# Sums over later key blocks in the first attention: rows added in pairs, one TensorE pass instead of two

### Which function is being tuned?

```python
def stick_breaking_core(q, k, v):
    seq = q.shape[2]
    scale = q.shape[-1] ** -0.5
    ...
    for start in range(0, seq, QBLK):          # QBLK = 128
        end = start + QBLK
        z = jnp.einsum('bhtd,bhsd->bhts', qf[:, :, start:end], kf[:, :, :end]) * scale
        earlier = jnp.arange(end)[None, :] < jnp.arange(start, end)[:, None]
        log_keep = jnp.where(earlier, jax.nn.log_sigmoid(-z), 0.0)
        csum = jnp.cumsum(log_keep, axis=-1)
        log_w = jax.nn.log_sigmoid(z) + (csum[..., -1:] - csum)
        w = jnp.where(earlier, jnp.exp(log_w), 0.0)
        outs.append(jnp.einsum('bhts,bhsd->bhtd', w, vf[:, :, :end]))
```

### Which lines change?

The sums over later blocks no longer need both parts of the 128 rows. `every` is minus one everywhere, so the sum over 128 rows is the same if row r and row r + 64 are added first. ScalarE copies the 768 columns of `keep` that hold blocks 1 to 3 into `soft` with the two halves of the partitions exchanged; VectorE adds `keep` to them, so each half holds the same 64 sums, and accumulates the later blocks. ScalarE rounds all 128 rows into `later`, and VectorE overwrites the lower 64 rows with the remainder. One pass of `every` over `later` then sums the rounded part and the remainder. The pass pair for region 2 leaves `own_sums` and is one pass of `later_sums`. The first head's `later_sums` moves from ahead of the value transposes into the memory product after them, and in the last pair from step 4 to step 7. VectorE does the second head's `keep` before the first head's remainder.

```diff
-LATER0, LATER = REGION[1][0], 5 * P
+LATER0, LATER = REGION[3][0], 6 * P
...
-        later_hi = [at("later_hi0", [P, LATER], 26, F32R), at("later_hi1", [P, LATER], A0 + 56, F32R)]
-        later_lo = [at("later_lo0", [P, LATER], 28.5, F32R), at("later_lo1", [P, LATER], A0 + 58.5, F32R)]
+        later = [at("later0", [P, LATER], 26, F32R), at("later1", [P, LATER], A0 + 56, F32R)]
...
             def own_sums(g, h):
-                pe.wait_ge(sb_klo, 2 * g + (h + 1))
+                pe.wait_ge(sb_klo, 6 * g + (3 * h + 2))
...
-                o, n = REGION[2]
-                for part in (keep_hi, keep_lo):
-                    pe.matmul(scores(h)[:, o + P:o + n], every[:], part[h][:, REGION[3][0]:REGION[3][0] + P],
-                              start=False, stop=(part is keep_lo), skip_group_check=True)
 
             def later_sums(g, h):
                 pe.wait_ge(sb_llo, 2 * g + (h + 1))
-                for i in (1, 0):
+                for i in (2, 1, 0):
                     o, n = REGION[i]
                     ro, rn = REGION[i + 1]
-                    for part in (later_hi, later_lo):
-                        mm = pe.matmul(scores(h)[:, o + P:o + n], every[:], part[h][:, ro - LATER0:ro - LATER0 + rn],
-                                       start=False, stop=(part is later_lo), skip_group_check=True)
+                    mm = pe.matmul(scores(h)[:, o + P:o + n], every[:], later[h][:, ro - LATER0:ro - LATER0 + rn],
+                                   start=False, stop=True, skip_group_check=True)
                 mm.then_inc(sb_summed, 1)
...
                 own_sums(g, 0)
-                later_sums(g, 0)
                 turn_v(g)
...
-                mem_product(u + 2, 1, 0)
+                mem_product(u + 2, 1, 0, between={6: lambda: later_sums(g, 0)})
                 own_sums(g, 1)
...
-                  {2: lambda: turn_v(last), 4: lambda: (own_sums(last, 0), later_sums(last, 0)), 7: lambda: pe.wait_ge(sb_v, PAIRS),
+                  {2: lambda: turn_v(last), 4: lambda: own_sums(last, 0), 7: lambda: (pe.wait_ge(sb_v, PAIRS), later_sums(last, 0)),
                    9: lambda: own_sums(last, 1), 10: lambda: later_sums(last, 1), 12: lambda: pv(last, 2)}, evacuated=False)
...
+                def turned_over(h):
+                    act.wait_ge(sb_klo, 6 * g + (3 * h + 1))
+                    for d in range(2):
+                        ins = act.activation(soft[h][HB * d:HB * d + HB, 0:LATER], keep[HB - HB * d:P - HB * d, LATER0:SCORES], ACT.Copy)
+                    ins.then_inc(sb_ln, 1)
+
+                def later_rounded(h):
+                    act.wait_ge(sb_klo, 6 * g + (3 * h + 3))
+                    act.activation(later[h][:], soft[h][:, 0:LATER], ACT.Copy).then_inc(sb_ln, 1)
...
                     act.activation(soft[h][:], soft[h][:], ACT.Exp, scale=-1.0).then_inc(sb_ln, 1)
...
+                    if h:
+                        turned_over(0)
                     act.activation(soft[h][:], soft[h][:], ACT.Ln, bias=1.0).then_inc(sb_ln, 1)
...
                 split_hi(u + 3)
+                later_rounded(0)
                 if not last:
                     act.wait_ge(unit_done, u + CREDIT + 2)
                     act.activation(q_hi[:], ps[:, 1, :], ACT.Copy, scale=float(HD_A) ** -0.5)
                     take(q_sb[:], 1, u + CREDIT + 2, scale=float(HD_A) ** -0.5)
+                turned_over(1)
                 act.wait_ge(sb_summed, 2 * g + 1)
                 act.activation(soft[0][:], scores(0)[:, 0:SCORES], ACT.Exp).then_inc(sb_w, 1)
                 if not last:
                     take_mem(u + 2, 1, 0)
                     split_hi(u + 4)
+                later_rounded(1)
                 act.wait_ge(sb_summed, 2 * g + 2)
                 act.activation(soft[1][:], scores(1)[:, 0:SCORES], ACT.Exp).then_inc(sb_w, 1)
...
+                def kept(h):
+                    dve.wait_ge(sb_ln, 10 * g + (4 * h + 3))
+                    dve.scalar_tensor_tensor(out=keep[:], in0=scores(h)[:, 0:SCORES], scalar=0.0, in1=soft[h][:],
+                                             op0=ALU.max, op1=ALU.add).then_inc(sb_klo, 1)
+                    dve.wait_ge(sb_klo, 6 * g + (3 * h + 1))
                     link(dve.tensor_copy(keep_hi[h][:], keep[:]))
+                def kept_lo(h):
                     dve.tensor_tensor(keep_lo[h][:], keep[:], keep_hi[h][:].bitcast(F32), ALU.subtract).then_inc(sb_klo, 1)
...
+                def later_added(h):
+                    f = soft[h]
+                    f2, f1 = REGION[2][0] - LATER0, REGION[1][0] - LATER0
+                    dve.wait_ge(sb_ln, 10 * g + (3 * h + 6))
+                    link(dve.tensor_tensor(f[:, 0:LATER], f[:, 0:LATER], keep[:, LATER0:SCORES], ALU.add))
+                    link(dve.tensor_tensor(f[:, f2 + P:f2 + 2 * P], f[:, f2 + P:f2 + 2 * P], f[:, 0:P], ALU.add))
+                    dve.tensor_tensor(f[:, f1 + P:f1 + 3 * P], f[:, f1 + P:f1 + 3 * P], f[:, f2:f2 + 2 * P], ALU.add).then_inc(sb_klo, 1)
+
+                def later_lo(h):
+                    dve.wait_ge(sb_ln, 10 * g + (2 * h + 8))
+                    dve.tensor_tensor(later[h][HB:P, :], soft[h][HB:P, 0:LATER], later[h][HB:P, :].bitcast(F32),
                                       ALU.subtract).then_inc(sb_llo, 1)
...
+                kept(0)
+                kept_lo(0)
+                later_added(0)
+                if g == PAIRS - 1:
+                    v_taken(g)
+                dve.wait_ge(sb_klo, 6 * g + 3)
+                kept(1)
+                later_lo(0)
+                kept_lo(1)
+                if g < PAIRS - 1:
+                    v_taken(g)
+                later_added(1)
+                later_lo(1)
```

More of the change, by code:

```diff
@@ L1560, in pair @@
                     act.activation(soft[h][:], scores(h)[:, 0:SCORES], ACT.Abs).then_inc(sb_ln, 1)
-                    act.wait_ge(sb_ln, 3 * (2 * g + h) + 1)
+                    act.wait_ge(sb_ln, 10 * g + (3 * h + 1))
                     act.activation(soft[h][:], soft[h][:], ACT.Exp, scale=-1.0).then_inc(sb_ln, 1)
-                    act.wait_ge(sb_ln, 3 * (2 * g + h) + 2)
+                    act.wait_ge(sb_ln, 10 * g + (3 * h + 2))
+                    if h:
+                        turned_over(0)
                     act.activation(soft[h][:], soft[h][:], ACT.Ln, bias=1.0).then_inc(sb_ln, 1)
@@ L2469, in pair @@
                     link(dve.tensor_copy(keep_hi[h][:], keep[:]))
+                def kept_lo(h):
                     dve.tensor_tensor(keep_lo[h][:], keep[:], keep_hi[h][:].bitcast(F32), ALU.subtract).then_inc(sb_klo, 1)
[L2471 to L2480, removed]
-                                      ALU.subtract).then_inc(sb_llo, 1)
-                    dve.wait_ge(sb_llo, 2 * g + (h + 1))
+                def later_added(h):
[5 more added lines that the diff above has]
+                    dve.tensor_tensor(f[:, f1 + P:f1 + 3 * P], f[:, f1 + P:f1 + 3 * P], f[:, f2:f2 + 2 * P], ALU.add).then_inc(sb_klo, 1)
```

### What does the profiler show before the change?

How to read it: one execution, slowest core, us unless ns; L and a number is a source line. 1 busy time by engine, 2 the same in 40 slices (tenths; PEclk the granted TensorE clock), 3 DMA queues, 4 the chain that set the end, 5 groups by cost and what they waited for, 6 DMA issues and landing times.

```text
span 1409.9 us, 24659 instructions
## 1 busy us (share of the span) xinstructions
PE 1390.2 (99%) x9640; PEld 1170.1 (83%) x9640; DVE 788.6 (56%) x968; ACT 694.4 (49%) x1208; POOL 796.7 (57%) x601
## 2 busy tenths in 40 slices
PE   8999999999999999999999999999999999999998
PEld 6888888787889888888888887788878888999987
DVE  5566665547645434333545765634449756877732
ACT  6555555536446544444423368455554434444543
POOL 4444444357347666666656455964338864765782
PEclk9999999999999999999999999999999999999999
DMA  5222222222131222232333312200013322323232
GB/s 211 90 90 75 90 75 75 74 94 87 60 135 46 76 92 102 90 103 89 105 105 105 134 46 75 76 33 4 4 60 120 105 90 90 106 99 104 96 105 75
DMA packets 34222, 123.04 MB, mean 87 GB/s; under 512 B 3792, under 2 KB 4304, under 8 KB 34000
## 3 DMA queue, kind: packets, MB, share of 16 engines
q1 hardware_dynamic: 33408, 119.51, 24.9%
q10 hardware_dynamic: 720, 2.20, 0.4%
HBM read 119.59 MB, written 2.10 MB: 86 GB/s over the span
## 4 chain that ended last, share of the span: by engine, by line
PE 91%; DVE 5%; ACT 2%; POOL 1%; issue 1%; DMA 1%; SPq 0%; ACTq 0%; POOLq 0%; DVEq 0%
PE ps L578 16%; PE ps L580 16%; PE ps L579 16%; PE ps L1419 3%; PE ps L1421 3%; PE ps L1420 3%; PE ps L1356 2%; PE ps L1358 2%; PE ps L1357 2%; PE ps L1487 1%; PE ps L1488 1%; PE ps L1489 1%; PE ps L685 1%; PE ps L700 1%; PE ps L713 1%; PE ps L950 1%
## 5 line engine op out<-in xcount | busy, mean ns | idle before, releaser
L2206 POOL TENSOR_TENSOR w_lo<-stage,w_hi 128x512 fp32r<-128x512 f32 x378 | 552.2, 1485 | 402.6 <-ACT w_hi L1518 402.5
L578 PE MATMUL ps<-x_hi,w_lo 128*128 128x512 f32 x712 | 281.6, 396 | 0.0
L580 PE MATMUL ps<-x_hi,w_hi 128*128 128x512 f32 x712 | 277.5, 390 | 0.0
L579 PE MATMUL ps<-x_lo,w_hi 128*128 128x512 f32 x712 | 277.4, 390 | 0.0
L1518 ACT ACTIVATE w_hi<-stage 128x512 fp32r<-128x512 f32 x378 | 216.3, 622 | 50.7 <-DMA stage<-w 39.1
L578 PEld LDWEIGHTS ps<-x_hi,w_lo 128*128 128x128 f32 x712 | 133.7, 188 | 29.9 <-issue 1.4
L579 PEld LDWEIGHTS ps<-x_lo,w_hi 128*128 128x128 f32 x712 | 133.8, 188 | 28.1 <-issue 1.4
L580 PEld LDWEIGHTS ps<-x_hi,w_hi 128*128 128x128 f32 x712 | 133.6, 188 | 27.9
L2715 DVE SCALAR_TENSOR_TENSOR conv<-ps,vcol,conv 128x511 f32<-128x511 f32 x44 | 32.9, 749 | 132.7 <-ACT conv L1738 132.7
L2387 POOL TENSOR_TENSOR w_lo<-stage,w_hi 128x512 fp32r<-128x512 f32 x44 | 75.3, 1740 | 54.0 <-DVE s_val L3075 54.0
L1738 ACT ACTIVATE conv<-ps,vcol 128x512 f32<-128x512 f32 x44 | 34.2, 778 | 121.3 <-PE ps L580 120.4
(11 more groups left out here) (519 smaller groups left out, 3477.0 us busy)
## 6 DMA issues: line engine op xcount, KB each, us to landing
stage<-w SPq DMA_DIRECT2D x211, 512.0 KB, 3.3
extra_stage<-w SPq DMA_DIRECT2D x6, 512.0 KB, 4.9
H<-xT SPq DMA_DIRECT2D x4, 512.0 KB, 7.6
mem<-memT SPq DMA_DIRECT2D x2, 512.0 KB, 11.1
pool_n<-pool_count ACTq DMA_DIRECT2D x1, 1024.0 KB, 5.7
outT<-outs SPq DMA_DIRECT2D x4, 256.0 KB, 2.0
outT<-outs SPq DMA_DIRECT2D x2, 384.0 KB, 2.7
w_small<-small ACTq DMA_DIRECT2D x1, 512.0 KB, 5.7
```

Of the source, the lines that this page charges most:

```text
L578: pe.matmul(out, wl, hi(k), start=first, stop=False)
L579: pe.matmul(out, wh, lo(k), start=False, stop=False)
L580: mm = pe.matmul(out, wh, hi(k), start=False, stop=end)
L2206: pool.tensor_tensor(unit_lo(b)[:, cols], unit_stage(b)[:, cols], unit_hi(b)[:, cols].bitcast(F32), ALU.subtract).then_inc(wlo_made, 1)
```

### How long did it take before?

| | us |
|---|---|
| median of three runs | 1413.56 |
| lowest, highest | 1413.24, 1414.33 |
| the profiled execution's own time | 1411.59 |
| its span in the trace | 1409.9 |
| TensorE busy | 1390.2 (99%) |
| VectorE busy | 788.6 (56%) |
| ScalarE busy | 694.4 (49%) |
| GpSimd busy | 796.7 (57%) |

### Faster or slower?

Slower: a run takes 1.3% more time than it did.

The changed kernel takes 1432.53 us (median of four runs, 1431.77 to 1432.92) beside 1413.4 us for the kernel before (1411.94 to 1414.33). The ratio is 1.0131, with a 95% interval of 1.0119 to 1.0144: 1.3% slower, 19 us. I had predicted 1417.0 us, with 1420.0 as the upper end.

The account below looks back on a forecast made before the run. TensorE, busy 99% of the span, was taken to bound the kernel. Seven pairs at +0.2 us (+1.4 us) and a last-pair chain 2 to 3 us longer made about +3.5 us: 1417.0 us, range 1411.5 to 1420.0.

Parts of the forecast that it names:

- The saving, 0.71 us per pair: TensorE's passes over later blocks go once instead of twice: 0.36 us less per head, 0.71 us per pair.
- The wait for the query's take, 1.1 us: ScalarE's added work delays the query's second take, so TensorE's memory product newly waits about 1.1 us in seven pairs.
- the 1.4 us of its sum: Pairs 1 to 7: -0.71 + 1.1 - 0.2 = +0.2 us per pair, +1.4 us for seven.
- The wait for the remainder of keep goes, because VectorE starts its second head earlier: TensorE's existing wait for this remainder, 0.2 us per pair, was to disappear.
- The last pair, forecast at 2 to 3 us: The chain to the last pair's second exponential gets 2 to 3 us longer, with its saved passes inside the wait.
- the wait for ScalarE's turned copies: In the last pair, VectorE waits for these copies, which delay the second logarithm; part of the 2 to 3 us.

### Why was the prediction wrong?

The prediction was 1417.0 us, the measured time 1432.53 us; the direction was right and the size was not, 19.1 us instead of 3.5.

**The main cause.** The new order puts VectorE's operations on data in SBUF, which are held up while GpSimd works on its own such operations, onto a chain for which TensorE waits in every pair: the first head's packed subtraction lies ahead of the second head's remainder of keep, a rounding on ScalarE lies inside the second head's chain, and GpSimd's subtractions have moved over both. In the kernel after, a 1280-column subtraction took 2.47 us over GpSimd's subtractions and 1.49 us clear of them, a 128-column addition 1.27 and 0.29 us, a 256-column addition 1.40 and 0.42 us. With GpSimd's work cut to 8 of 512 columns in both kernels, the changed one is only 1.65 us slower over pairs 1 to 7, instead of 15.1 us. So 13.5 of the 19.1 us exist only with GpSimd working beside. ScalarE's additions work together with it: with only them narrow (8 of 768 columns) 7.4 of the 15.1 us stay, and with both narrow the changed kernel is 5.9 us faster over pairs 1 to 7 than its control, the kernel before with GpSimd narrow. Such collisions are not new, and not more: in the third pair of the kernel before they stretched five operations by 4.6 us together, in the kernel after five by 4.9 us; over all 16 heads VectorE's seven operations per head, as many before as after, took 33 us longer beside GpSimd than with GpSimd narrow before the change and 35 us after it. But before, they lay where VectorE could spare the time, and taking GpSimd away gains that kernel only 2.05 us over the seven pairs. The Trainium skill, in "SBUF — State Buffer", section "SBUF: two separate sides", says that VectorE and GpSimd share one pair of ports as an exclusive lock, taken by a VectorE operation in a 2-port mode, or with two SBUF inputs against a GpSimd operation that reads SBUF, and that the one that starts first holds it for its whole instruction while the other blocks fully. The traces agree in which operations are held up, though no row shows the lock itself: what was stretched are casts, additions and subtractions from SBUF, while the operation on a PSUM operand took 1.49 us with GpSimd working and without, and a 768-column addition that began just before GpSimd did kept its 0.94 us.

**The saving, 0.71 us per pair.** The passes were priced rightly, but half of them stood ahead of a wait for the second head's keep remainder that the kernel before already had:

```profile
107.81 0.19 PEld L713 LDWEIGHTS ps<-keep_hi,suffix 128*128 128x128 f32 x1 [0.23 <-DVE keep_lo L2470]
```

They come back there. With the passes halved and nothing added the kernel took 1410.46 us for 1413.23 us: 2.8 us, not 5.7. The sum took the whole 0.71 us, since it held that this wait would go; only with GpSimd and ScalarE both narrow did the changed kernel gain in pairs 1 to 7 (5.9 us under its control).

**The wait for the query's take, 1.1 us.** Right: 1.03 us in the third pair. With GpSimd narrow, where the other stops are gone, the seven pairs are 1.65 us slower than the control's. The forecast's terms give 2.7 us for that comparison (1.1 - 0.71 = 0.39 us per pair; the control has no wait for the remainder of keep to lose), so the 1.4 us of its sum is not what this run confirms.

**"The wait for the remainder of keep goes, because VectorE starts its second head earlier": this step failed.** VectorE did start 2.1 us earlier in the pair, and finished 1.1 us later. Between the two the chain grew by 3.2 us: the first head's packed subtraction, put ahead of the second head's remainder, took 1.92 us (0.95 us alone), the subtraction for the remainder itself 0.98 us more than alone, and the cast before it 0.28 us more than in the kernel before. ScalarE's additions had moved GpSimd's four subtractions 1.7 us later in the pair, onto just this chain. So the wait did not go: in the third pair it became 0.70 us instead of 0.23, and 6.1 us over eight waits.

**The wait for the second head's packed remainder was in no term.** It was 1.62 us in the third pair and 11.4 us over seven waits, the largest of all. From the end of the remainder of keep (`keep_lo`) to the packed remainder VectorE and ScalarE needed 6.1 us, and TensorE has only the own sums and five blocks of a product, about 4.5 us, to do meanwhile. In the kernel before the same stretch was 4.7 us and ended 0.05 us ahead of the weight load of TensorE's passes:

```profile
110.67 1.80 DVE L2480 TENSOR_TENSOR later_lo<-keep,later_hi 128x640 fp32r<-128x640 f32 x1
112.52 0.19 PEld L726 LDWEIGHTS ps<-later_hi,every 128*128 128x128 f32 x1
```

There was next to no slack to spend. The trace of the kernel before holds these rows, but none of the rows that the forecast names reaches so far into the pair: it priced ScalarE's share of the new chain and left out that VectorE's must fit as well. Of the 6.1 us two additions beside GpSimd account for 1.96 us more than they take alone; without these the chain would be 4.1 us by its rows, less than TensorE's 4.5, and with GpSimd narrow this wait is indeed gone.

**The last pair, forecast at 2 to 3 us.** It lost 4.0 us; the direction and the wait for ScalarE's turned copies were right, the size was not. VectorE idles 1.83 us for ScalarE's turned copies and then does the second head's `keep` before the first head's packed remainder, which comes 16.8 us after the pair's start instead of 11.1. TensorE's timeline around that stop, in the kernel after:

```profile
283.45 0.64 PE L720 MATMUL ps<-later,every 128*128 128x128 f32 x3 [4.45 <-DVE later L2498]
...
284.85 0.63 PE L606 MATMUL ps<-o_hi,w_lo 128*128 128x512 f32 x1
285.28 0.63 PE L607 MATMUL ps<-o_hi,w_hi 128*128 128x512 f32 x1
...
289.15 0.39 PE L606 MATMUL ps<-o_hi,w_lo 128*128 128x512 f32 x1
289.38 0.40 PE L607 MATMUL ps<-o_hi,w_hi 128*128 128x512 f32 x1
```

After 4.45 us without work a pass of 512 columns takes 0.43 us instead of 0.23 for 3.4 us; the granted clock of those windows is 0.59 and 0.56. Here most of that hides behind the second head's packed remainder, which was ready only at 288.34 us. With GpSimd and ScalarE both narrow the last pair still takes 4.6 us more than its control (there at half clock after the stop), so their load isn't what it needs. In that kernel the first head's packed remainder comes 15.1 us after the pair's start, for 9.9 us in the control. By VectorE's rows 1.7 us of the difference are idle time for the turned copies, which take only 0.4 us there but stand behind the second head's exponential in ScalarE's order; 2.4 us are the second head's `keep` and its cast, 0.6 us the copy of the values out of PSUM, all now ahead of that remainder. That points to the order of the two engines' programs; no order nor the place of the first head's passes was tried by itself, and this part stays argued.

### What carries over to other kernels?

Before saving TensorE passes behind a chain on other engines, look at how far that chain ends ahead of them: here it was 0.05 us, and what was added to it was paid in every pair. Price a VectorE operation on SBUF data by what runs on GpSimd at that moment, not by its columns alone: in the third pair of the kernel after, each that was stretched took 1 us more, one of 0.29 us as much as one of 1.49, so a small one pays most for its size. The sum of these stretches says little (33 us before, 35 us after); what counts is whether TensorE waits behind the operation that is stretched. And work added to ScalarE moves whatever waits for ScalarE, GpSimd's operations among it, to another place over VectorE's chain.

### What the hardware did that I had not expected

The stretch does not follow size: 0.97 to 0.98 us in the third pair of the kernel after, on operations of 0.29, 0.42, 0.83, 0.95 and 1.49 us alike, while one of GpSimd's own operations takes 1.27 us when undisturbed. Elsewhere it is not that even: the second head's cast of 1280 columns took 1.52 us for 0.83 in the third pair of the kernel before, and 1.02 and 1.27 us in the last pair of the kernel after. It falls on single operations: in the kernel after, VectorE lost 4.9 us so between the second head's cast and its additions in one pair, at an unchanged share of busy time (56% before and after), so the page's totals don't show it.

One stop of 4 to 5 us in TensorE's work was followed by 3.4 us (kernel after) to about 7 us (GpSimd narrow) at half the clock (1.2 GHz); the stops of 0.7 to 1.6 us in pairs 1 to 7 left the granted clock at 1.00.
